# Output weights loaded whole and split by GpSimd during the attention

**Profile.** How to read it: one execution, slowest core, us unless ns; L and a number is a source line. 1 busy time by engine, 2 the same in 40 slices (tenths; PEclk the granted TensorE clock), 3 DMA queues, 4 the chain that set the end, 5 groups by cost and what they waited for, 6 DMA issues and landing times.

```text
span 1325.9 us, 20710 instructions
## 1 busy us (share of the span) xinstructions
PE 1254.6 (95%) x7753; PEld 1101.3 (83%) x7753; DVE 676.9 (51%) x1871; ACT 453.5 (34%) x1209; POOL 147.5 (11%) x181
## 2 busy tenths in 40 slices
PE   5488999999999999999999999999998969999996
PEld 2487999999999999999999987777775637888874
DVE  0678212110035555430013457887889547888873
ACT  1673000011101111111111138877888522434341
POOL 0122000000012112100000023413340000000000
PEclk8699999999999999999999999999999979999998
DMA  9422412121214545621214486544625384555521
GB/s 350 140 96 94 177 52 91 52 80 63 79 64 152 184 146 176 238 99 66 78 49 149 152 252 175 161 123 99 202 66 164 118 247 143 170 180 180 187 93 49
DMA packets 117068, 180.12 MB, mean 136 GB/s; under 512 B 12179, under 2 KB 86580, under 8 KB 113117
## 3 DMA queue, kind: packets, MB, share of 16 engines
q1 hardware_dynamic: 105430, 138.63, 32.7%
q0 software_dynamic: 11552, 40.36, 9.3%
HBM read 119.57 MB, written 59.51 MB: 135 GB/s over the span
## 4 chain that ended last, share of the span: by engine, by line
PE 85%; DVE 9%; DMA 3%; issue 1%; ACT 1%; SPq 1%; POOL 0%; DVEq 0%; ACTq 0%
PE psum L1024 22%; PE psum L1025 22%; PE psum L1026 22%; PE psum L1167 5%; PE psum L1192 5%; PE psum L1178 5%; DVE h_lo L1559 2%; DMA ada_w<-w_ada 2%; PE psum L1201 1%; DVE h_f L1555 1%; PE psum L1234 1%; PE psum L1087 1%; DVE logits L1843 1%; PE psum L1265 1%; PE psum L979 1%
## 5 line engine op out<-in xcount | busy, mean ns | idle before, releaser
L1024 PE MATMUL psum<-h_hi,w_hi 128*128 128x416 f32 (+1 forms) x1200 | 425.5, 355 | 15.6 <-DVE h_f L1607 10.3
L1025 PE MATMUL psum<-h_lo,w_hi 128*128 128x416 f32 (+1 forms) x1200 | 420.5, 350 | 0.0
L1026 PE MATMUL psum<-h_hi,w_lo 128*128 128x416 f32 (+1 forms) x1200 | 418.8, 349 | 0.0
L1024 PEld LDWEIGHTS psum<-h_hi,w_hi 128*128 128x128 f32 x1200 | 226.3, 189 | 23.4 <-issue 17.2
L1025 PEld LDWEIGHTS psum<-h_lo,w_hi 128*128 128x128 f32 x1200 | 226.4, 189 | 1.3
L1026 PEld LDWEIGHTS psum<-h_hi,w_lo 128*128 128x128 f32 x1200 | 226.2, 188 | 1.3
L1447 ACT ACTIVATE probs<-logits,stats 128x256 f32<-128x256 f32 (+1 forms) x352 | 160.7, 458 | 51.9 <-DVE stats L1843 51.4
L1772 DVE COPY main<-psum 128x416 f32<-128x416 f32 (+1 forms) x70 | 39.5, 581 | 160.0 <-PE psum L1026 160.0
L1024 PE MATMUL psum<-wo_hi,y_hi 128*128 128x512 f32 x288 | 116.8, 406 | 3.7 <-DVE y_lo L1940 3.7
L1026 PE MATMUL psum<-wo_hi,y_lo 128*128 128x512 f32 x288 | 114.3, 397 | 0.0
L1025 PE MATMUL psum<-wo_lo,y_hi 128*128 128x512 f32 x288 | 114.1, 396 | 0.0
(11 more groups left out here) (257 smaller groups left out, 1524.0 us busy)
## 6 DMA issues: line engine op xcount, KB each, us to landing
w_raw<-w_tiles POOLq DMA_DIRECT2D x30, 512.0 KB, 5.1
mix_dram<-o_st POOLq DMA_DIRECT2D x36, 264.0 KB, 3.7
mix_in<-mix_dram SPq DMA_DIRECT2D x16, 594.0 KB, 4.0
gate_dram<-main SPq DMA_DIRECT2D x9, 1024.0 KB, 3.9
qk_dram<-main SPq DMA_DIRECT2D x9, 1024.0 KB, 5.6
ada_w<-w_ada SPq DMA_DIRECT2D x4, 2048.0 KB, 17.2
x_in<-x_prompt SPq DMA_DIRECT2D x16, 512.0 KB, 4.5
plain_dram<-main SPq DMA_DIRECT2D x8, 1024.0 KB, 4.0
```

The source lines that it names most:

```text
L1024: pe.matmul(out, hi, mhi, start=start, stop=False)
L1025: pe.matmul(out, hi, mlo, start=False, stop=False)
L1026: return pe.matmul(out, lo, mhi, start=False, stop=stop)
```

**Starting point.**

| what | us |
|---|---|
| median of 3 runs | 1327.99 (1325.37 to 1328.5) |
| profiled execution, its own time | 1327.56 |
| its span in the trace | 1325.9 |
| TensorE busy | 1254.6 (95%) |
| VectorE busy | 676.9 (51%) |
| ScalarE busy | 453.5 (34%) |
| GpSimd busy | 147.5 (11%) |

**Computes.**

```python
h = rmsnorm(x) * (1 + scale(c)) + shift(c)
parts = split(h @ w_in)                 # 14 parts, 3840 columns
a = pool_mix(pu)                        # trailing means, small matmul
b = mix of 3 dilated attentions         # 6 heads x 64, dilations 1, 4, 16, 128 keys back
c = cb * conv3(cc * ch)
d = sliding_window_attention(sq, sk, sv)   # 4 query heads, 2 key heads, window 128, sinks
y = concat(a, b, c, d) * silu(gates)    # width 1152
x = x + gate(c) * (y @ w_out)           # w_out: 1152 x 1024
y_prompt, y_sample = rmsnorm(x) * final_g
```

**Patch.** All nine raw blocks are loaded at the start of the attention into the place of their low parts. GpSimd casts each into its high part and subtracts in place, one block after each of the groups 13, 14, 29, 30 and 34 to 38: blocks 5 to 8 during the first two pairs, blocks 0 to 4 in the last pair, once the sliding-window operands are free. The loads of the last pair's periods, ScalarE's casts and VectorE's subtractions are gone. The stretch of memory of the two raw buffers stays reserved for `dec_pz`, which no longer waits for the split.

```diff
--- before.py
+++ after.py
@@ -216,7 +216,7 @@
         q_swa = ap_.put("q_swa", [P, T])
         k_swa = ap_.put("k_swa", [P, T])
         v_swa = ap_.put("v_swa", [P, 16, 64])
-        assert ap_.at <= w_at
+        assert ap_.at <= swa_at + 5 * D * 4
 
         ZN_TILES = list(range(0, 6)) + list(range(V0, GATE1))
         ZN = {"pu": (0, 256), "ch": (256, 512), "cc": (512, 768), "dv": (768, 1152), "sv": (1152, 1280),
@@ -232,7 +232,8 @@
         bp = Plan(w_at)
         wo_lo = bp.put("wo_lo", [P, Y, D], F32R)
         raw_at = bp.at
-        wo_raw = [bp.put(f"wo_raw{b}", [P, D]) for b in range(2)]
+        wo_raw = Plan(w_at).put("wo_raw", [P, Y, D])
+        bp.put("dec_pz_place", [P, 2 * D])
         attention_at = bp.at
         bias_swa = bp.put("bias_swa", [P, 2, 256])
         dec_at = bp.at
@@ -326,7 +327,7 @@
         o_turned = sem("o_turned")
         o_copied = sem("o_copied")
         mix_stored = [sem(f"mix_stored{b}") for b in range(4)]
-        wo_loaded = [sem(f"wo_loaded{b}") for b in range(2)]
+        wo_loaded = sem("wo_loaded")
         wo_hi_ready = sem("wo_hi_ready")
         wo_split = sem("wo_split")
         fg_loaded = sem("fg_loaded")
@@ -478,6 +479,8 @@
                 m.then_inc(alt_ready, 1)
 
         PIECE_DMAS, SWA_DMAS = 2, 4
+        SPLIT_AFTER = (13, 14, 29, 30, 34, 35, 36, 37, 38)
+        SPLIT_BLOCKS = (5, 6, 7, 8, 0, 1, 2, 3, 4)
         V_DMAS = (1, 4, 1)
 
         ZS_STORES = 11
@@ -794,6 +797,10 @@
 
 
             load_swa(sp, 0)
+            for b in range(2):
+                sp.wait_ge(main_stored[b], 16 * main_stores(NT + b))
+            for k in range(Y):
+                sp.dma_start(wo_raw[:, k, :], w_out[:, k, :]).then_inc(wo_loaded, 16)
             for p in (1, 2):
                 sp.wait_ge(pv_done, RUN[p - 1] + 16)
                 load_v(sp, p, 0)
@@ -810,11 +817,6 @@
 
 
             sp.wait_ge(dec_s_ready, 2)
-            for k in range(Y):
-                if k >= 2:
-                    sp.wait_ge(wo_split, k - 1)
-                sp.dma_start(wo_raw[k % 2][:], w_out[:, k, :]).then_inc(wo_loaded[k % 2], 16)
-
             for b in range(NS):
                 for c in range(3):
                     if b:
@@ -956,6 +958,17 @@
                 pool.wait_ge(s_done, RUN[p] + (16 if p < 2 else 0) + 4 * (r + 1))
                 alt_copy(pool, p, ALT_ORDER[p][1], r)
 
+            def split_out(i, k):
+
+                if i == 0:
+                    pool.wait_ge(wo_loaded, 16 * Y)
+                if k == 0:
+                    pool.wait_ge(pv_done, RUN[2])
+                nc.gpsimd.tensor_copy(wo_hi[:, k, :], wo_raw[:, k, :]).then_inc(wo_hi_ready, 1)
+                pool.wait_ge(wo_hi_ready, i + 1)
+                nc.gpsimd.tensor_tensor(wo_lo[:, k, :], wo_raw[:, k, :], wo_hi[:, k, :].bitcast(F32), ALU.subtract).then_inc(
+                    wo_split, 1)
+
             first_order(0)
             for g in range(UNITS // 4):
                 for p in range(3):
@@ -965,6 +978,8 @@
                     if p and g + 2 == SWA_RUN[p - 1] // 4:
                         first_order(p)
                 mixes(g)
+                if g in SPLIT_AFTER:
+                    split_out(SPLIT_AFTER.index(g), SPLIT_BLOCKS[SPLIT_AFTER.index(g)])
 
 
 
@@ -1421,11 +1436,6 @@
             walk(act, evac)
 
 
-            def weights(k):
-
-                act.wait_ge(wo_loaded[k % 2], 16 * (k // 2 + 1))
-                nc.scalar.copy(wo_hi[:, k, :], wo_raw[k % 2][:]).then_inc(wo_hi_ready, 1)
-
             def decode(s):
                 if s == 10:
                     act.wait_ge(dec_neg, 1)
@@ -1466,10 +1476,6 @@
             for s in range(PERIODS):
                 for x in last_steps(s):
                     decode(x)
-                    if x == 8:
-                        act.wait_ge(pv_done, RUN[2])
-                    if x % 2 == 0 and 14 <= x <= 2 * Y + 12:
-                        weights(x // 2 - 7)
                 g = group_after(s - PV_LAG - 2)
                 if g is not None:
                     copy_o(g)
@@ -1812,7 +1818,6 @@
                     link(dve.reciprocal(dec_small[0:32, 5:6], dec_small[0:32, 5:6]))
                     dve.tensor_scalar(dec_ps[:], dec_ps[:], dec_small[0:32, 5:6], None, ALU.mult).then_inc(dec_pn, 1)
                 if s == 33:
-                    dve.wait_ge(wo_split, Y)
                     dve.memset(dec_psz[:], 0.0)
                     link(dve.memset(dec_pz[:], 0.0))
                 own = lambda ap, n: ap.rearrange("p (s x) -> p s x", s=NS)[:, :, 0:n]
@@ -1825,12 +1830,6 @@
                     dve.wait_ge(dec_pt_done, 2)
                     dve.tensor_copy(own(dec_psz[:], 4), heads(psum[:, DEC_BANK, 0:32], 4))
                     dve.tensor_copy(dec_pst4[:], psum[0:NS, DEC_BANK, 32:64]).then_inc(dec_pt_ready, 1)
-
-            def weights(k):
-
-                dve.wait_ge(wo_hi_ready, k + 1)
-                dve.tensor_tensor(wo_lo[:, k, :], wo_raw[k % 2][:], wo_hi[:, k, :].bitcast(F32), ALU.subtract).then_inc(
-                    wo_split, 1)
 
             def logits(s):
                 for x, (n, u) in enumerate(pair(s)):
@@ -1867,8 +1866,6 @@
 
             for s in range(PERIODS):
                 for x in last_steps(s):
-                    if x % 2 == 0 and 16 <= x <= 2 * Y + 14:
-                        weights(x // 2 - 8)
                     decode(x)
                 g = group_after(s - PV_LAG - 1)
                 if g is not None and short_group(g):
```

**Outcome.** About level: a run takes 0.41% less time than it did.

The changed kernel took 1321.68 us (median of 12 runs, 1318.49 to 1323.64), the kernel before, beside it, 1327.82 us. The ratio is 0.9959, with a 95% interval from 0.9950 to 0.9969: 6.1 us or 0.4% faster. The profiled execution's span fell from 1325.9 to 1320.1 us.

What follows compares the result with a forecast made beforehand. TensorE sets the attention's pace except at 992 to 1022 us, where VectorE limits; 5.5 to 6.3 us of idle time back and about half a microsecond behind it, summed as 1328 - 6 = 1322 us, range 1318 to 1327 us.

Steps and rivals of the forecast that it cites:

- VectorE is the limit: Last pair of heads, 992 to 1022 us: VectorE busy 29.09 of 30 us, overloaded by 11.2 us of low-part subtractions.
- The size, 6 us: Attention, last pair of heads: total gain expected, taking 1328 us to 1322 us.
- the idle time of the busiest 30 us: TensorE, 992 to 1022 us: 5.5 to 6.3 us of its 6.35 us idle time would come back.
- The term behind the stretch: TensorE's wait right behind 992 to 1022 us: about half a microsecond more gained.
- Nothing follows that would swallow it.: After the last pair's split: weight loads start earlier too, output stage starts when attention ends, so the gain stays.
- the four early blocks: GpSimd's first four splits: delay the last pair's reordering copies by about 5 us, less than their lead.
- The strongest rival: Some 50 us of splitting: VectorE a quarter longer, losing 10 to 12 us; about 1332 us; slower by over 0.3%: 0.07.
- GpSimd's time per block: GpSimd's split of one 1024-column block: estimated 2.3 + 3.3 = 5.6 us, done well before the output stage.

**Why the prediction was right, and which of its steps missed.**

The predicted 1322 us met 1321.68 us, and that it met so closely is luck. The mechanism was right, but the gain in the last pair was sized too small (6 us, measured 8.1 us), and a loss ahead of it was not foreseen (4 us). That leaves 4.1 us in the attention; another 1.1 us came from the output stage, which the prediction had unchanged, and 0.7 us of the traced difference lie ahead of the attention.

**The main cause.** The change is faster because the nine subtractions (1.2 us each on VectorE) and the nine casts (1.04 us each on ScalarE) are gone from some 30 us of the last pair, in which VectorE was busy for 29.1 us of 30 and TensorE idled for 6.35 us. After the change TensorE idles for 0.8 us there. With the loads moved early but casts and subtractions left where they were, the kernel took 1325.68 us beside 1325.58 us for the kernel before: the gain is the relief of the two engines and not the loads.

**VectorE is the limit.** The prediction said that VectorE's nine subtractions overload the stretch. This held. With only the subtractions put back, at times when GpSimd was out of their way, nothing was gained any more from 993 us to the end of the attention, where the same kernel without them gained 7.3 us. The kernel took 1327.95 us (1326.24 us for the kernel before beside it); 2.7 us of what it lost were a collision of another operation with GpSimd. What the prediction mentioned but did not price by itself is ScalarE: with only the casts put back the kernel took 1322.14 us where it took 1317.32 us without them. In its trace ScalarE was busy without a gap for 20 us and TensorE waited 3.0 us for one of its copies. Without either, that kernel gained 8.3 us. The casts alone lose 4.8 us of it, the subtractions alone all of it, so the two losses do not add; both had to go.

**The size, 6 us.** The prediction counted 5.5 to 6.3 us for the idle time of the busiest 30 us and half a microsecond behind it. Measured by the starts of the stores of outputs in the last pair, 8.1 us were gained. In the busiest 30 us TensorE's idle time fell from 6.35 to 0.8 us, as predicted. The term behind the stretch was mis-sized: one wait of 1.37 us right behind it went where half a microsecond was counted. And idle time is not all of it: over the same 389 matmuls TensorE needed 8.2 us less, of which 6.9 us were idle time; the other 1.3 us were not in the sum.

**"Nothing follows that would swallow it."** Nothing followed, but something went ahead, and this step failed. The prediction looked at the four early blocks only for what they delay on GpSimd. The reordering copies of the last pair did come 2.2 and 3.4 us later, as foreseen with room to spare. But two of the four casts ran while VectorE built the bias tables. Two table operations took 1705 and 1735 ns where 586 ns was the longest before, TensorE waited 1.3 and 1.7 us, and once its clock fell behind the wait, to 0.66 on average over 5 us. By the starts of the stores that cost 1.1 and 2.9 us. With these four blocks split one or two groups away from the tables, and nothing else changed, the kernel took 1317.32 us, 0.9936 of the kernel before, and no table operation was longer than 584 ns.

**The strongest rival: GpSimd and VectorE hinder each other.** The prediction named it as a slowing of all of VectorE's work by a quarter, which would have taken the whole gain. It came true in another form. The operations that read one operand from PSUM did not change with 31 us of splitting beside them; the logits and the copies of the probabilities, in the page of the kernel before and of the changed one:

```profile
L1843 DVE CUSTOM_DVE_ANT_0 logits<-psum,bias_dil 128x256 f32<-128x256 f32 (+1 forms) x288 | 87.9, 361 | 41.0 <-PE psum L1167 40.8
...
L1858 DVE COPY probs_t<-psum 128x512 f32<-128x512 f32 x111 | 71.8, 682 | 6.3 <-PE psum L1178 6.3
```

```profile
L1842 DVE CUSTOM_DVE_ANT_0 logits<-psum,bias_dil 128x256 f32<-128x256 f32 (+1 forms) x288 | 88.0, 361 | 44.6 <-PE psum L1182 44.2
...
L1857 DVE COPY probs_t<-psum 128x512 f32<-128x512 f32 x111 | 71.9, 683 | 6.0 <-PE psum L1193 6.0
```

Only operations whose operands all lie in SBUF were held up, and those were blocked, not slowed. The Trainium skill, SBUF — State Buffer, section "Who interferes with whom", calls it an exclusive lock: a VectorE operation in a two-port mode cannot run together with a GpSimd operation, and the second to start waits for the whole of the first. By the same section of the Trainium skill a VectorE operation with two inputs in SBUF contends with a GpSimd operation that reads SBUF. The traces agree that the operation is blocked: a subtraction of 1.2 us, which has two inputs in SBUF, took 5.61 us, begun during a GpSimd copy. For the scalings (1735 ns instead of 0.35 us beside a store's issue and a cast) no trace shows the mode they ran in, and they had begun 0.5 us before the cast, so the order of starts alone does not tell who waited.

**GpSimd's time per block.** Estimated at 5.6 us, measured at 3.4 us (a cast of 1066 ns, a subtraction of 2367 ns). The cast was scaled from a copy that reorders its columns, and the subtraction from one of 384 columns. The error cost nothing that shows. Even at 5.6 us a block the last five would have been done by an estimated 1035 us, from 1001 us on, and the attention ended after 1070 us; this is argued and not run.

**Open.** The output stage became 1.1 us shorter without any wait of TensorE changing. The traces show where: 700 consecutive matmuls with the output weights took 172.17 us in the kernel before and 170.75 us in the changed one. They took 170.75 to 170.77 us in all kernels in which GpSimd did some of the splitting, also in those that gained nothing in the attention, and 172.17 us with the loads moved alone. So this part of the gain belongs to the change and not to the relief of VectorE and ScalarE; its cause is not known. Whether the two collisions cost 3 us (ratios) or 4.4 us (spans) is not settled, since the two kernels were not timed side by side.

**What to carry to other kernels.**

When work moves to GpSimd, list what VectorE does at that time with all operands in SBUF (tables, scalings, subtractions); here these were held up, while operations that read PSUM went on untouched. Place GpSimd's work one step away from them: here that brought 3 to 4.4 us, where the change itself brought 6.1 us. When two engines are both nearly full, taking the load off one gains only part, so ask of the second before sizing the gain from the first.

**What the runs showed of the hardware.**

- GpSimd held up a VectorE operation through a whole run of back-to-back operations, not only through one: a subtraction of 1.2 us took 5.61 us beside two reordering copies, a store's issue and two casts, and a scaling of 0.84 us took 3.39 us beside a cast and two copies.
- A short wait can cost more than itself: behind waits of TensorE of 1.66 and 2.98 us the granted clock averaged 0.66 and 0.50 over the following 5 us. It need not: behind a wait of 1.31 us at 880 us it stayed at 1.00, and so it did in the kernel before behind one of 1.92 us at 1013 us and, with VectorE subtracting clear of GpSimd, behind one of 2.24 us at 1024 us.
- GpSimd casts 1024 columns in order in 1066 ns, but takes 1148 ns to copy 512 columns reordered.
